# A hybrid DeltaNet layer: ScalarE's order in the triangular rounds, the set-up in parts, and another place for z

### Which function is being tuned?

```python
def hybrid_mixer(x, ...):
    a_qkv, a_z, a_decay, a_beta, b_q, b_k, b_v, gate_a, gate_b = jnp.split(x @ w_in, splits, axis=-1)
    qkv = jax.nn.silu(causal_depthwise_conv(a_qkv, conv_w)).astype(f32)   # 4 taps; 8 heads of 128
    ...
    o_a = gated_delta_rule_chunked(dq, dk, dv, g, beta)                   # chunks of 64
    o_a = o_a * lax.rsqrt(jnp.mean(jnp.square(o_a), -1, keepdims=True) + RMS_EPS) * dn_norm_g
    o_a = (o_a * jax.nn.silu(a_z).reshape(hd)).reshape(B, S, DN_V)
    y_a = o_a @ w_br_a
    ...                                                                   # y_b: dilated attention
    h = jax.nn.sigmoid(gate_a) * y_a + jax.nn.sigmoid(gate_b) * y_b
    return h @ w_mix_out

def unit_lower_inverse(n):          # of each chunk: the triangular rounds
    t, p = jnp.eye(C) + n, n
    for _ in range(int(math.log2(C)) - 1):
        p = p @ p
        t = t + t @ p
    return t

def step(state, xs):                # the chain over the chunks of a head
    v_new = u_n - jnp.einsum('bhcd,bhde->bhce', w_n, state)
    o_n = jnp.einsum('bhcd,bhde->bhce', qd_n, state) + jnp.einsum('bhcs,bhse->bhce', qk_n, v_new)
    state = gt_n[..., None, None] * state + jnp.einsum('bhcd,bhce->bhde', kd_n, v_new)
    return state, o_n

def reference(x, mem, ...):
    mix = hybrid_mixer(x, ...)
    x = layer_norm(DEEPNORM_ALPHA * x + mix, ...)
    x = layer_norm(DEEPNORM_ALPHA * x + memory_cross_attention(x, mem, ...), ...)
    return layer_norm(DEEPNORM_ALPHA * x + swiglu_ffn(x, ...), ...)
```

### Which lines change?

Set-up: unit 1 is loaded after the third eighth of x instead of the first; unit 0 and the first eighth of x are rounded and split in parts; TensorE takes unit 0 on three eighths, then unit 1 on three, then both in turn. V's second bank is another one, and Q's product of the first head is put ahead of the wait for the copies of V. DeltaNet: ScalarE spreads one block, copies the chain's link, spreads the other block, copies the next link; the silu of the next head's keys is put from the end of round 2 to the head of round 5, the sixth; the first share of the projection has three pieces instead of four, the second three instead of two. Last stage: z lies in the buffer of the second gate, not in that of the second probabilities; the gating of the DeltaNet output is put from ahead of the second softmax to behind it, and the second gate's first half waits for it.

```diff
--- before.py
+++ after.py
@@ -297,13 +297,18 @@
         k.set_up.V_COPIED = V_COPIED
         SMALL = 6
         CONSTS = 9 + len(k.xpad) + 3
-        DB_BANKS, K_BANKS, V_BANKS = (0, 1), (6, 7), (3, 0)
+        DB_BANKS, K_BANKS, V_BANKS = (0, 1), (6, 7), (3, 1)
+        EIGHTHS = 3
+        FIRST_HALVES = (slice(0, HALF), slice(HALF, SEQ))
+        BLOCKS = 2
         @on(nc.sync)
         def _(sync):
             load_units(k, sync, 0, 1)
             for m in range(KT):
                 sync.dma_start(xn[:, m, :], a["x_frame"][m * P:(m + 1) * P, :]).then_inc(x_loaded[m], 16)
-                if m == 0:
+                if m == EIGHTHS - 1:
                     load_units(k, sync, 1, 2)
             load_units(k, sync, 2, 3)
             sync.dma_start(k.cw[:, :], a["conv_w"]).then_inc(small_loaded, 16)
@@ -343,14 +348,16 @@
                 return lambda x, m: x[:, m, f * HALF:(f + 1) * HALF]
 
 
-            for m in range(KT):
-                pe.wait_ge(x_split, m + 1)
-                for u, banks in ((0, DB_BANKS), (1, K_BANKS)):
-                    pe.wait_ge(k.w_split, u + 1)
-                    for f in range(2):
-                        last = turned_unit(k, pe, u, ps[banks[f]][:, :], k.xh, k.xl, half_frame(f), m, m + 1)
-                    if m == KT - 1:
-                        last.then_inc(k.w_used, 1)
+            steps = ([(0, m) for m in range(EIGHTHS)] + [(1, m) for m in range(EIGHTHS)]
+                     + [(u, m) for m in range(EIGHTHS, KT) for u in range(2)])
+            for u, m in steps:
+                for f in range(2):
+                    pe.wait_ge(x_split, f + 1 if m == 0 else m + 2)
+                    if (u, m) != (0, 0):
+                        pe.wait_ge(k.w_split, u + 1)
+                    last = turned_unit(k, pe, u, ps[(DB_BANKS, K_BANKS)[u][f]][:, :], k.xh, k.xl, half_frame(f), m, m + 1)
+                if m == KT - 1:
+                    last.then_inc(k.w_used, 1)
 
             pe.wait_ge(k.w_split, 3)
             turned_unit(k, pe, 2, ps[V_BANKS[0]][:, :], k.xh, k.xl, half_frame(0), 0, KT // 2)
@@ -367,11 +374,17 @@
 
         @on(nc.scalar)
         def _(act):
-            round_unit(k, act, 0)
-            for m in range(KT):
+            act.wait_ge(k.w_loaded[0], 16)
+            hi, raw = split_part(k, 0, 0), tiles(k.raw[0])
+            act.activation(hi[:, 0:BLOCKS, :], raw[:, 0:BLOCKS, :], ACT.Copy)
+            act.wait_ge(x_loaded[0], 16)
+            for half in FIRST_HALVES:
+                act.activation(k.xh[:, 0, half], xn[:, 0, half], ACT.Copy).then_inc(x_rounded, 1)
+            act.activation(hi[:, BLOCKS:KT, :], raw[:, BLOCKS:KT, :], ACT.Copy).then_inc(k.w_rounded, 1)
+            for m in range(1, KT):
                 act.wait_ge(x_loaded[m], 16)
                 act.activation(k.xh[:, m, :], xn[:, m, :], ACT.Copy).then_inc(x_rounded, 1)
-                if m == 0:
+                if m == EIGHTHS - 1:
                     round_unit(k, act, 1)
             round_unit(k, act, 2)
             round_unit(k, act, 3)
@@ -403,11 +416,19 @@
 
         @on(nc.vector)
         def _(dve):
-            rest_unit(k, dve, 0)
-            for m in range(KT):
-                dve.wait_ge(x_rounded, m + 1)
+            hi, lo, raw = split_part(k, 0, 0), split_part(k, 0, 1), tiles(k.raw[0])
+            dve.wait_ge(x_rounded, 1)
+            dve.tensor_tensor(lo[:, 0:BLOCKS, :], raw[:, 0:BLOCKS, :], hi[:, 0:BLOCKS, :].bitcast(F32), ALU.subtract)
+            for f, half in enumerate(FIRST_HALVES):
+                dve.wait_ge(x_rounded, f + 1)
+                dve.tensor_tensor(k.xl[:, 0, half], xn[:, 0, half], k.xh[:, 0, half].bitcast(F32), ALU.subtract).then_inc(x_split, 1)
+            dve.wait_ge(k.w_rounded, 1)
+            dve.tensor_tensor(lo[:, BLOCKS:KT, :], raw[:, BLOCKS:KT, :], hi[:, BLOCKS:KT, :].bitcast(F32),
+                              ALU.subtract).then_inc(k.w_split, 1)
+            for m in range(1, KT):
+                dve.wait_ge(x_rounded, m + 2)
                 dve.tensor_tensor(k.xl[:, m, :], xn[:, m, :], k.xh[:, m, :].bitcast(F32), ALU.subtract).then_inc(x_split, 1)
-                if m == 0:
+                if m == EIGHTHS - 1:
                     rest_unit(k, dve, 1)
             rest_unit(k, dve, 2)
             rest_unit(k, dve, 3)
@@ -735,7 +756,7 @@
 
         PIECES = 5 * KT
 
-        CUTS = (0, 4, 6, 12, 18, 24, 25, 26, 27, 28, 29, 30, 31, 32, 33, 36, 37, 38, PIECES)
+        CUTS = (0, 3, 6, 12, 18, 24, 25, 26, 27, 28, 29, 30, 31, 32, 33, 36, 37, 38, PIECES)
 
         V0_COPIED, V1_COPIED = 1, 3
 
@@ -932,13 +953,14 @@
 
             return t[BLOCKS[e], slice(0, TT) if j is None else slice(4 * j, 4 * j + 4), BLOCKS[e]]
 
-        def spread_p(copy, j):
+        def spread_p(copy, j, blocks=(0, 1)):
 
 
             turned = tiles(DC[BLOCKS[j], 0:HALF])
-            for e in range(2):
+            for e in blocks:
                 last = copy(diag(p_full, e, j), turned[:, :, BLOCKS[e]])
-            last.then_inc(s.p_full_done[j], 1)
+            if 1 in blocks:
+                last.then_inc(s.p_full_done[j], 1)
 
         def half(a, j, e=None):
 
@@ -1042,6 +1064,8 @@
             if h == HEADS:
                 round_unit(k, act, V_UNITS + 3)
             for r in range(6):
+                if r == 5:
+                    silu(act, h, K)
                 for j in range(2):
                     if r < 5:
                         act.wait_ge(s.dd_done, 12 * g + 2 * r + j + 1)
@@ -1050,13 +1074,11 @@
                     act_link(k, act, chain_bank, g - 1, slot(r, j))
                 if r < 5:
                     act.wait_ge(s.p_turned, 5 * g + r + 1)
-                    spread_p(lambda out, src: act.activation(out, src, ACT.Copy), 0)
                     for j in range(2):
+                        spread_p(lambda out, src: act.activation(out, src, ACT.Copy), 0, blocks=(j,))
                         act_link(k, act, chain_bank, g - 1, slot(r, 2 + j))
                 if r == 0:
                     split_round(act, unit(h, 2))
-                elif r == 2:
-                    silu(act, h, K)
                 elif r == V0_COPIED:
                     copy_proj(act, h, V, 0)
                 elif r == V1_COPIED:
@@ -1201,8 +1223,8 @@
         def _(pe):
 
             pe.sem_inc(s.half_done, 2)
+            pieces(pe, 0, 4 * KT, PIECES)
             pe.wait_ge(k.set_up.copied, k.set_up.V_COPIED)
-            pieces(pe, 0, 4 * KT, PIECES)
             pe.wait_ge(k.set_up.gam_read, 2)
             for g in range(HEADS):
                 pe_step(pe, g)
@@ -1229,7 +1251,7 @@
 
         @on(nc.gpsimd)
         def _(pool):
-            pool.wait_ge(k.set_up.x_split, KT)
+            pool.wait_ge(k.set_up.x_split, KT + 1)
             for b in range(2):
                 pool.memset(qd[b][:, :, :], 0.0).then_inc(s.qd_zero, 1)
             pool.wait_ge(k.set_up.gam_done, 1)
@@ -1550,7 +1572,7 @@
         ob = sb("ob", [P, HG * P])
         ga, gb = sb("ga", [P, D_MODEL]), sb("gb", [P, D_MODEL])
         pr = [sb(f"pr{i}", [P, ALL_KEYS])[:, :] for i in range(2)]
-        z = pr[1][:, 0:D_MODEL]
+        z = gb[:, :]
         bst, mv = sb("bst", [P, 3, 12]), sb("mv", [P, 3, 2])
         rs, unused = sb("rs", [P, 3]), sb("unused", [P, 1])
         mx, nm, l, rl = (sb(n, [P, HG]) for n in ("mx", "nm", "l", "rl"))
@@ -1941,6 +1963,7 @@
             splits(LAST_UNIT["ga1"] + OWN_SLOTS + 1)
             exps(2)
 
+            act.wait_ge(s.oa_ready, 1)
             gate("gb0", gb[:, H0], ACT.Copy)
             copy_p(2)
             splits(LAST_UNIT["gb0"] + OWN_SLOTS + 1)
@@ -2043,9 +2066,6 @@
                 p = pr[hh % 2]
 
                 after(dve, s.turned, TR_USE[f"p{hh - 2}2"] + 1 if hh >= 2 else 0)
-                if hh == 1:
-
-                    dve.wait_ge(s.oa_ready, 1)
                 for g in range(GROUPS):
                     o = slice(KEY_OFF[g], KEY_OFF[g] + KEYS[g])
                     last = dve.tensor_tensor(p[:, o], SC[:, SC_OFF[g]:SC_OFF[g] + KEYS[g]], mask[:, o], ALU.add)
@@ -2100,19 +2120,22 @@
             for i, m in enumerate(mem_tiles):
                 dve.wait_ge(s.mem_rounded, i + 1)
                 dve.tensor_tensor(meml[:, m, :], memory[i], memh[:, m, :].bitcast(F32), ALU.subtract).then_inc(s.mem_split, 1)
-            rests(LAST_UNIT["ga0"])
-            dve.wait_ge(s.rs_done, 1)
-            for h in range(HEADS):
-                last = dve.scalar_tensor_tensor(out=k.oa[:, h, :], in0=k.oa[:, h, :], scalar=k.orms[:, h:h + 1],
-                                                in1=k.dn_g[:, :], op0=ALU.mult, op1=ALU.mult)
-            last.then_inc(s.oa_step, 1)
-            rests(LAST_UNIT["ga0"] + 1)
-            dve.wait_ge(s.z_done, 1)
-            dve.wait_ge(s.oa_step, 1)
-            dve.tensor_tensor(k.oa[:, :, :], k.oa[:, :, :], tiles(z), ALU.mult).then_inc(s.oa_ready, 1)
+            def gate_output():
+                dve.wait_ge(s.rs_done, 1)
```

(10 more changed lines are left out.)

### Where does the old version spend its time?

The page is one execution under the profiler, slowest core; times in us unless marked ns, Lnnn a source line. Parts: engine busy times, 40 slices in busy tenths (PEclk is TensorE's granted clock), DMA queues, the critical chain, the costliest instruction groups (busy, mean ns, idle before and its releaser), DMA issues.

```text
span 925.3 us, 16167 instructions; the slowest of 8 cores (910.7 to 925.3 us)
## 1 busy us (share of the span) xinstructions
PE 873.0 (94%) x5072; PEld 740.6 (80%) x5072; DVE 624.2 (67%) x987; ACT 506.1 (55%) x910; POOL 48.3 (5%) x63
## 2 busy tenths in 40 slices
PE   5999999999999999999898999998999999799996
PEld 4887888888888888888677889986777797588885
DVE  4466675856758567585755837768867974778776
ACT  5255454555455554555545355549676865657573
POOL 0020020200102001020100000000000000000000
PEclk9999999999999999999999999999999999878887
DMA  8400100100010000101111337556678996599990
GB/s 252 162 35 12 36 23 24 47 24 25 24 46 25 24 24 24 46 24 47 48 46 52 108 99 249 182 160 208 222 231 264 338 335 224 159 278 323 326 323 24
DMA packets 34113, 118.47 MB, mean 128 GB/s; under 512 B 4208, under 2 KB 5616, under 8 KB 34032
## 3 DMA queue, kind: packets, MB, share of 16 engines
q1 hardware_dynamic: 33024, 113.78, 38.1%
q0 software_dynamic: 1008, 3.67, 1.5%
HBM read 116.91 MB, written 0.52 MB: 127 GB/s over the span
## 4 chain that ended last, share of the span: by engine, by line
PE 83%; DVE 6%; ACT 4%; issue 4%; DMA 3%; ACTq 0%; DVEq 0%; SPq 0%
PE PP L232 7%; PE PP L234 7%; PE PP L233 7%; PE PP L253 5%; PE PP L255 5%; PE PP L254 5%; PE DA L860 3%; DMA raw<-in_weights 3%; PE DB L860 2%; PE ai_p L233 2%; PE ai_p L234 2%; PE ai_p L232 2%; PE DC L873 2%; PE DA L803 2%; DVE wlo L227 2%
## 5 line engine op out<-in xcount | busy, mean ns | idle before, releaser
L227 DVE TENSOR_TENSOR wlo<-raw,whi 128x1024 fp32r<-128x1024 f32 x115 | 141.0, 1245 | 55.3 <-ACT whi L222 53.7
L232 PE MATMUL PP<-xh,whi 128*128 128x512 f32 (+2 forms) x320 | 125.8, 393 | 2.1 <-ACTq L1214 1.4
L222 ACT ACTIVATE whi<-raw 128x1024 fp32r<-128x1024 f32 x115 | 118.6, 1052 | 14.9 <-DMA raw<-in_weights 10.8
L234 PE MATMUL PP<-xh,wlo 128*128 128x512 f32 (+2 forms) x320 | 115.7, 362 | 0.0
L233 PE MATMUL PP<-xl,whi 128*128 128x512 f32 (+2 forms) x320 | 115.3, 360 | 0.0
L253 PE MATMUL PP<-whi,xh 128*128 128x512 f32 x166 | 70.7, 426 | 4.9 <-DVE wlo L227 3.6
L234 PEld LDWEIGHTS PP<-xh,wlo 128*128 128x128 f32 x320 | 60.2, 188 | 9.8
L255 PE MATMUL PP<-whi,xl 128*128 128x512 f32 x166 | 67.7, 408 | 0.0
L232 PEld LDWEIGHTS PP<-xh,whi 128*128 128x128 f32 x320 | 60.6, 189 | 8.7 <-issue 2.4
L254 PE MATMUL PP<-wlo,xh 128*128 128x512 f32 x166 | 67.5, 407 | 0.0
L233 PEld LDWEIGHTS PP<-xl,whi 128*128 128x128 f32 x320 | 60.7, 190 | 6.0
(11 more groups left out here) (411 smaller groups left out, 2052.0 us busy)
## 6 DMA issues: line engine op xcount, KB each, us to landing
raw<-in_weights SPq DMA_DIRECT2D x153, 512.0 KB, 5.3
pr<-in_weights SPq DMA_DIRECT2D x20, 512.0 KB, 8.6
oa<-in_weights SPq DMA_DIRECT2D x10, 512.0 KB, 7.5
qT<-in_weights SPq DMA_DIRECT2D x10, 512.0 KB, 8.2
ga<-in_weights SPq DMA_DIRECT2D x10, 512.0 KB, 8.7
xn<-in_x_frame SPq DMA_DIRECT2D x8, 512.0 KB, 12.1
turned_p<-in_ln_g POOLq DMA_DIRECT2D x3, 512.0 KB, 5.5
turned_p<-in_ln_b POOLq DMA_DIRECT2D x3, 512.0 KB, 7.9
```

The lines of the kernel that those rows point to most:

```text
L222: act.activation(split_part(k, u, 0), tiles(k.raw[raw_slot(u)]), ACT.Copy).then_inc(k.w_rounded, 1)
L227: dve.tensor_tensor(split_part(k, u, 1), tiles(k.raw[raw_slot(u)]), split_part(k, u, 0).bitcast(F32), ALU.subtract).then_inc(k.w_split, 1)
L232: pe.matmul(out, w_hi, x_hi, start=first, stop=False)
L234: return pe.matmul(out, w_lo, x_hi, start=False, stop=last)
```

### What were the times without the change?

| What | us |
|---|---|
| Measured, median of 3 | 927.74 |
| Profiled execution's own time; its span on the slowest core | 926.71; 925.3 |
| Spans of the 8 cores | 910.7 to 925.3 |
| Busy over the span: TensorE, VectorE, ScalarE | 873.0, 624.2, 506.1 |
| Set-up, 0 to 55: TensorE busy | 43.25 of 55 |
| One DeltaNet step, 169 to 226: TensorE, VectorE, ScalarE busy | 56.19, 37.95, 29.55 of 57 |
| In it, from round 1's first product to round 2's, and so on to round 5's | 5.27, 4.84, 5.40, 5.35 |
| Last stage, 630 to 700: TensorE, VectorE, ScalarE busy | 65.14, 56.15, 51.78 of 70 |
| Last stage, 700 to 925: TensorE busy; its granted clock | 207.94 of 225; 0.88 of full |

### What was predicted before the run?

TensorE was taken to bound the DeltaNet stage, with only its few waits winnable. DeltaNet 7.5, set-up 0.8 and 1.4, last stage 0.8 sum to 10.5 us; forecast 918 us, between 911 and 925 us.

### Did it help?

New time over old: 0.9882, so faster.

The changed kernel took 915.46 us (median of 4 runs, 914.69 to 915.94), the kernel before 926.93 us beside it; the ratio is 0.9882 with a 95% interval of 0.985 to 0.9915. That is 10.9 us (0.0118 x 926.93), between 7.9 and 13.9 us.

The account below looks back on a forecast made before the run.

Parts of the forecast that it names:

- the chain's copy: DeltaNet round 1: ScalarE's copy of the chain, put between the spread's halves, comes about 0.4 us sooner per step.
- the set-up: Before the first DeltaNet step: 0.8 us from TensorE's earlier start plus 1.4 us from Q's product no longer waiting.
- the last stage: DeltaNet output's gating, 3.4 us of VectorE, moves behind the next softmax; weights behind it wait instead, so 0.8 us won.
- the strongest way to the other side: Late second half of the spread stalls matmuls 0.4 us, five rounds in eight steps: 16 us lost against 10.5, 933 us.
- The silu of the next keys: DeltaNet: moved from round 2 into ScalarE's 2.50 us idle in the sixth round, it frees round 3's copies: 0.55 us per step.
- The piece given to the time of the squares: DeltaNet: a projection share gives one piece to the time of the squared norms, where TensorE waits: 0.2 us per step.
- the start: Set-up: splitting the first unit and x by parts starts TensorE about 1.5 us sooner, counted as 0.8 us.
- Q's wait: Set-up: Q's product waits 1.4 us for the copies of V; all 1.4 us were to go.
- TensorE would run dry between the first eighths of x: Set-up: TensorE, still slow, may run dry there, so about 1.5 us of earlier start was counted as 0.8 us.
- later waits for transfers: After the gains: some may be lost where weights' transfers are waited for, 7.59 and 9.85 us in the chain ending last.

### Why the prediction held in sum, and which of its terms were off

**The main cause.** The gain comes from ScalarE's order and the shares in the DeltaNet steps. With the edits of the DeltaNet steps alone (the place of the chain's copy, the place of the silu, the shares of the projection) the kernel took 921.02 us instead of 927.52 us, 6.5 us of the 10.9 us that the whole change brought; and with the whole change the third step, traced through, takes 55.50 us instead of 56.80 us. The engines do almost the same work; TensorE, which bounds this stage, stops waiting for ScalarE. The sum, 10.5 us forecast against 10.9 us measured, came out closer than its terms: the set-up brought 1.4 us less than forecast and the last stage 1.2 to 1.6 us more, and that these two cancel is luck.

**The chain's copy** was to come sooner by being put between the two halves of ScalarE's copy that spreads a round's blocks. It was priced at 0.4 us, in round 1 alone. It measured 0.25 us in each of two rounds, 1 (5.27 to 5.02) and 4 (5.35 to 5.10), with this edit alone. The mechanism is as forecast: only the rounds gain in which the link of the chain (the bit of it that is run in this gap of the round) is a copy of new values. The 0.4 us were too much because the second half does come late: a wait of 0.15 us stands before round 2's products. And round 4, with the same kind of link, had been left out. That a late second half would slow five rounds in each step by 0.4 us, the strongest way to the other side, did not happen; no round grew.

**The silu of the next keys**, moved from round 2 to the sixth round, was priced at 0.55 us in round 3 and at nothing in the sixth round. On the mean of the cores round 3 of that step falls by about 0.46 us, with this edit alone (5.40 to 4.94) as in the whole change (to 4.93), and the sixth round does not grow. ScalarE's work is the same 2.3 us; it stands now where the engine waited 2.50 us anyway. In the changed kernel's trace the table load lasts 1.28 us, and the silu begins 1.30 us after the load does (206.29 to 207.59 us). The Trainium skill ("ScalarE: Activation LUTs", "What ACT_TABLE_LOAD costs") gives a load of about 1283 ns and a drain of some 1380 ns more for each switch of tables. The trace agrees on the load, but no such drain stands between the load and the silu here.

**The piece given to the time of the squares**, one piece of the projection moved behind the turning of K, was priced at 0.2 us and comes out at 0.35 us: the stretch from the last products of a step to the next turning of K loses 0.70 us (4.68 to 3.98), the stretch from there to the norms' products grows by 0.43 us, and the one behind it loses 0.08 us. No run had this edit alone; the three edits together less the other two alone leave 0.36 us on the mean of the cores. The matmuls' wait of 0.2 us before the norms' products, on which the price stood, was not all: the waits of TensorE's weight loads are listed apart from those of its matmuls, and for the same products they held 0.6 us in the kernel before:

```profile
PEld DA L803 <- issue: 0.6, 1, 0.6
```

So a step was to lose 1.15 us, and the third lost 1.30 us. The others are not all like it: from the second step to the sixth they lose 0.9 to 1.6 us, and the first and the seventh, the first of which has no chain and the second of which takes one piece more than before, 0.4 and 0.3 us. From the first step's turning of K to the last step's it is 7.4 us, and 8.1 us with the piece of 0.70 us that now stands behind the first mark; 7.5 us were forecast for the whole stage, the last step included.

**The set-up** was the term that failed: 2.2 us were forecast (0.8 for the start, all 1.4 of Q's wait), and with the set-up's part alone the first step begins 0.81 us sooner on the mean of the cores. Q's product was freed of the wait for V's copies, but the same engine queue still released it: the wait that is left, 0.7 us, is for ScalarE, whose first act in the new stage is to free the PSUM banks, and it comes to that only behind the set-up. TensorE started 0.75 us sooner, but 0.64 us was lost again before the first step. The forecast had feared that TensorE would run dry between the first eighths of x while it is still slow, and both show: it runs dry on two cores, once for 1.2 us, 0.2 us on the mean, and 10.9 instead of 10.0 of its first matmuls last over 0.5 us, about another 0.2 us. The rest is not traced.

**The last stage** was forecast at 0.8 us, because the weights behind the gating of the DeltaNet output would wait instead. They do not: the split that TensorE needs next stands ahead of the gating in the new order, the second softmax is not held up by it, and with this part alone three waits of TensorE for split weights, 2.2 us together on the slowest core, are gone. The third of the attention scores' products comes 11.0 us after the second instead of 13.5, 2.4 us sooner, and on cores of one clock (0.985 of full and more on the mean of a run) about 2 us of it seems to reach the end (1.8 and 2.0 us in two comparisons, with standard errors of 0.9 and 1.0 us). That later waits for transfers would take some of it back is seen on single cores only.

By the mean spans of cores with a clock of 0.985 and more, the parts alone win 7.0 us (DeltaNet, 914.8 to 907.8), 1.8 us (last stage) and 0.9 us (set-up, 915.0 to 914.1), together 9.7 us, and the whole 12.5 us (914.8 to 902.3). The 2.8 us between them are about one and a half standard errors (1.9 us, from the scatter of the cores' spans). A part of them is seen sooner: on the mean of the eight cores of each profile the last step's turning of K comes 7.4 us earlier with the DeltaNet part alone, 0.7 us with the set-up's, and 9.0 us with the whole change (447.9 to 438.9), which is 0.9 us more than the two together. The rest lies behind, where cores of one clock scatter by over 4 us (405.9 to 410.3 us from the last products of the DeltaNet stage to the end, in the changed kernel's profile). Why the parts win more together stays open.

### What carries over to other kernels?

When one engine serves both a chain and a bulk copy, put the chain's short link between the halves of the bulk copy: only the half that comes later pays, and here it paid 0.15 us for 0.4. A long function costs nothing where its engine waits anyway; look in the timeline for the gap before the next instruction that depends on another engine, and see that what moves there is no longer than the gap. Before a wait is struck from the sum, ask which instruction would release it next: the one that stands behind it in the same queue may keep half of it.

### What did the runs show that was not expected?

In the last 100 us the granted clock splits the cores, in the result's profiles and in most others. The windows view of the kernel before, 840 to 900 us, first core 0, then core 2 (stretch and its length; busy us and instructions of TensorE, its weight loads, VectorE, ScalarE and GpSimd; granted clock; DMA share; GB/s):

```profile
840.00:900.00 60.00, 60.00 (x236) 49.76 (x236) 47.11 (x50) 39.74 (x51) 0.00 (x0) 0.81 0.99 322
```

```profile
840.00:900.00 60.00, 60.00 (x268) 48.77 (x267) 53.30 (x56) 43.48 (x54) 0.00 (x0) 1.00 1.00 335
```

Core 0 runs 236 matmuls where core 2 runs 268. The cores with the lower clock come in pairs (0 and 1, 2 and 3, ...), another choice in each run, and end about 10 us later: 925.1 us on the mean of 18 cores against 914.8 us of 34, in the runs of the kernel before on one chip. The slowest core, and so the time, is such a core in all four runs of the changed kernel; a gain of 2 us is better read on cores of one clock. What picks the pairs no run shows, and it is not bound to the end: in the profile of the changed kernel with the last stage as before, cores 6 and 7 had 0.81 already from 652 us to about 810 us.

In the last DeltaNet step the clock of cores 2 and 4 fell to half after several short idles. The windows view of the kernel before, core 4, same columns:

```profile
468.00:470.00 2.00, 1.36 (x10) 1.27 (x10) 1.50 (x2) 0.78 (x2) 0.00 (x0) 1.00 0.00 0
470.00:474.00 4.00, 3.91 (x16) 3.39 (x15) 0.29 (x1) 0.85 (x3) 0.00 (x0) 0.50 0.43 131
474.00:477.00 3.00, 3.00 (x11) 2.61 (x11) 1.14 (x3) 0.75 (x2) 0.00 (x0) 0.52 0.00 0
```

From 455 us on TensorE had been idle for 1.56, 0.79, 2.25 and 1.33 us, the last up to 468.63 us; from 470 to 477 us it ran at half clock, 1.2 GHz, and round 0 of this step took 8.87 us where cores 0 and 6, with the same last idle, took 5.77 us: 3.1 us. In the profile of the changed kernel it was core 6, the slowest, with 7.38 us. Cores 1, 3, 5 and 7 of the kernel before had half clock earlier in the step, for some 3.4 us from about 458 us, but there it shortened an idle of TensorE to 0.6 or 0.7 us (2.3 us on the other four), and their step was no longer for it: 55.5 us from the turning of K to the last products, as on cores 0 and 6, against 58.6 us on cores 2 and 4. The clock of 1.00 up to 700 us in the table ahead is that of core 0. Why the clock fell on some cores and not on others no run shows.
